# Sparse-attention mixer: the copy of the transposed weights is split between ScalarE and VectorE

**Profile.** One profiled execution on the slowest core, in us unless ns is written; L12 is line 12 of the kernel. 1 busy time (PEld: TensorE's weight loads), 2 busy tenths in 40 slices (PEclk: granted clock), 3 DMA queues, 4 the chain that ended last, 5 costly groups with the idle time before them and its releaser, 6 DMA issues.

```text
span 1822.4 us, 22826 instructions
## 1 busy us (share of the span) xinstructions
PE 1488.3 (82%) x9942; PEld 712.0 (39%) x9942; DVE 457.1 (25%) x978; ACT 261.6 (14%) x551; POOL 80.7 (4%) x140
## 2 busy tenths in 40 slices
PE   9998777999998879999977866877799677676685
PEld 5654443765543434445522212322164222122231
DVE  2441111567411214864300100000043000000001
ACT  1420000137211101164100000000012000000000
POOL 2100000101000000111100000000000000000000
PEclk9999999999999999999988888887899888778887
DMA  8689999998799999596999999999989999999997
GB/s 303 241 354 426 426 427 423 357 379 336 275 394 412 425 425 388 208 412 231 378 430 431 430 431 429 431 430 428 419 355 395 431 430 430 430 430 430 430 427 292
DMA packets 116237, 708.95 MB, mean 389 GB/s; under 512 B 8392, under 2 KB 13496, under 8 KB 75168
## 3 DMA queue, kind: packets, MB, share of 16 engines
q1 hardware_dynamic: 110208, 697.13, 92.6%
q0 software_dynamic: 3680, 7.65, 1.2%
q10 hardware_dynamic: 2240, 2.57, 0.4%
HBM read 706.09 MB, written 1.05 MB: 388 GB/s over the span
## 4 chain that ended last, share of the span: by engine, by line
PE 53%; DMA 38%; DVE 5%; issue 2%; SPq 1%; ACT 1%; POOL 0%; DVEq 0%; ACTq 0%; POOLq 0%
DMA ring<-in_moe_w 16%; DMA work<-in_moe_w 11%; PE pa L911 8%; PE pb L875 8%; DMA ring<-in_moe_w_down 5%; PE acc L1007 3%; PE pa L931 3%; PE acc L1624 3%; PE pb L851 3%; PE acc L1618 2%; PE acc L1524 2%; DMA work<-in_moe_w_down 2%; DMA mod<-in_moe_w 2%; PE acc L1513 2%; DMA work<-in_moe_w_up 1%
## 5 line engine op out<-in xcount | busy, mean ns | idle before, releaser
L875 PE MATMUL pb<-ring,XT 128*32 128x256 f32 (+1 forms) x2400 | 317.1, 524 | 60.3 <-DMA ring<-in_moe_w 55.2
L911 PE MATMUL pa<-ring,work 128*32 128x512 f32 x944 | 208.7, 729 | 65.1 <-DMA ring<-in_moe_w 40.1
L875 PEld LDWEIGHTS pb<-ring,XT 128*32 128x32 f32 x2400 | 98.0, 116 | 218.6 <-issue 103.5
L875 PE MATMUL pb<-work,XT 128*32 128x512 f32 (+1 forms) x672 | 145.7, 569 | 34.1 <-DMA work<-in_moe_w 30.5
L1065 DVE TENSOR_TENSOR work<-work,pb 128x256 f32<-128x256 f32 (+1 forms) x32 | 17.8, 555 | 539.3 <-PE pb L875 445.5
L1007 PE MATMUL acc<-XT,work 128*128 128x512 f32 x256 | 118.5, 606 | 30.7 <-DVE XT L1084 19.4
L931 PE MATMUL pa<-work,HM 128*128 128x128 f32 x896 | 111.3, 285 | 16.2 <-issue 16.2
L931 PEld LDWEIGHTS pa<-work,HM 128*128 128x128 f32 x896 | 110.3, 201 | 31.1 <-issue 31.1
L1016 ACT COPY XT<-pa 128x512 f32<-128x512 f32 x32 | 18.8, 586 | 702.2 <-PE pa L931 695.3
L911 PEld LDWEIGHTS pa<-ring,work 128*32 128x32 f32 x944 | 47.3, 129 | 163.6 <-issue 69.9
L911 PE MATMUL pa<-work 128*32 128x512 f32 x256 | 82.7, 729 | 26.6 <-DMA work<-in_moe_w 22.3
(11 more groups left out here) (432 smaller groups left out, 1738.8 us busy)
## 6 DMA issues: line engine op xcount, KB each, us to landing
ring<-in_moe_w SPq DMA_DIRECT2D x134, 2048.0 KB
work<-in_moe_w SPq DMA_DIRECT2D x43, 2048.0 KB
ring<-in_moe_w_up SPq DMA_DIRECT2D x26, 2048.0 KB
ring<-in_moe_w_gate SPq DMA_DIRECT2D x25, 2048.0 KB
ring<-in_moe_w_down SPq DMA_DIRECT2D x23, 2048.0 KB
ring<-in_w_mod SPq DMA_DIRECT2D x40, 1024.0 KB
mod<-in_moe_w SPq DMA_DIRECT2D x13, 2048.0 KB
work<-in_moe_w_down SPq DMA_DIRECT2D x4, 2048.0 KB
```

The lines of the kernel that those rows point to most:

```text
L875: last = nc.tensor.matmul(hbank[m][j * CAP:(j + 1) * CAP, :], m_xg[:, k, j * CAP:(j + 1) * CAP], slot_of(per * m + j // held)[:, at:at + f ...
L911: last = nc.tensor.matmul(pa[j * CAP:(j + 1) * CAP, h, :], m_ht[:, c, j * CAP:(j + 1) * CAP], slot_of(i)[:, at:at + 512], start=(c == 0), ...
```

**Old kernel.**

| what | value |
|---|---|
| time, median of 3 runs | 1821.72 us (1820.66 to 1822.72) |
| the profiled execution's own time | 1824.42 us |
| span of its profile | 1822.4 us |
| TensorE busy | 1488.3 us (82%) |
| VectorE busy | 457.1 us (25%) |
| ScalarE busy | 261.6 us (14%) |
| HBM traffic | 388 GB/s over the span |
| chain that ended last | TensorE 53%, DMA 38%, VectorE 5%, ScalarE 1% |

**Reference program.**

```python
def nsa_mixer(x, w_in, cmp_pos, w_ck1, w_ck2, w_cv1, w_cv2, gate_b, w_o):
    h = x @ w_in
    q, kc, vc, ks, vs, kw, vw, g = jnp.split(h, NSA_SPLITS, axis=-1)
    ...
    o_cmp, p_cmp = nsa_compressed(q, k_cmp, v_cmp)
    sel_idx = nsa_select_blocks(p_cmp)
    o_slc = nsa_selected(q, kv(ks), kv(vs), sel_idx)
    o_win = nsa_window(q, kv(kw), kv(vw))
    gates = jax.nn.sigmoid(g + gate_b).reshape(B, S, NSA_BRANCHES, NSA_GROUPS, NSA_HPG, 1)
    o = gates[:, :, 0] * o_cmp + gates[:, :, 1] * o_slc + gates[:, :, 2] * o_win
    return o.reshape(B, S, C_MIX) @ w_o
```

**Patch.** For the sparse attention the copy of the transposed weights out of PSUM is done in two parts. ScalarE copies the first bank (columns 0 to 511) of each item, VectorE the second (256 or 512 columns), behind its normalising of item i-1. VectorE's loop gets one iteration more for the last copy. Each part adds one to the semaphore, and TensorE waits for both. The other two attentions stay as they are, but for counts that are offset by 16.

```diff
+        CAUSAL = dict(shared_copy=False, e=t_e, ...)
+        WHOLE = dict(shared_copy=False, e=t_e, ...)
+
+        def copied(ph, sp, j):
+
+            return ph.att0 + (16 if ph.kind == "gqa" else 0) + (2 if sp["shared_copy"] else 1) * (j + 1)
 
         def att_tensor(pe, ph, sp):
...
                     if j >= 1:
-                        pe.wait_ge(s_ptc, n0 + j)
+                        pe.wait_ge(s_ptc, copied(ph, sp, j - 1))
...
                 if j >= 0:
-                    pe.wait_ge(s_ptc, n0 + j + 1)
+                    pe.wait_ge(s_ptc, copied(ph, sp, j))
...
         def att_scalar(act, ph, sp):
...
-                    w = sp["width"](j)
+                    w = 512 if sp["shared_copy"] else sp["width"](j)
                     nc.scalar.copy(sp["pt"][:, j % 2, 0:w], acc[:, 1, 0:w]).then_inc(s_ptc, 1)
...
         def att_vector(dve, ph, link, sp):
...
-            for i in range(n + 1):
+            for i in range(n + (2 if sp["shared_copy"] else 1)):
...
-                if j >= 0:
+                if 0 <= j < n:
                     dve.wait_ge(s_exp, n0 + j + 1)
...
                     last.then_inc(s_norm, 1)
+                j = i - 2
+                if sp["shared_copy"] and j >= 0:
+                    dve.wait_ge(s_pt, n0 + j + 1)
+                    if j >= 2:
+                        dve.wait_ge(s_pv, n0 + j - 1)
+                    w = sp["width"](j)
+                    v.tensor_copy(sp["pt"][:, j % 2, 512:w], acc[:, 1, 512:w]).then_inc(s_ptc, 1)
                 if sp["extra_vector"]:
                     sp["extra_vector"](dve, i)
...
+            more = dict(CAUSAL, shared_copy=True)
+            return dict(more, scores=scores, values=values, more_blocks=more_blocks, ...)
```

More of the change, by code:

```diff
@@ L1485, in s_banks @@
             return (pa, pb)[i % 2]
-        CAUSAL = dict(e=t_e, more_blocks=None, width=lambda i: 6 * P, rows=[(0, 0, P), (P, 2, TOK)], blocks=[(0, 0), (P, P), (2 * P, 512), (3 * P, 512 + P), (512, TOK), (512 + P, 512 + TOK)])
-        WHOLE = dict(e=t_e, more_blocks=None, width=lambda i: 8 * P, rows=[(0, 0, 512)], blocks=[(b * P, b * P) for b in range(8)])
+        CAUSAL = dict(shared_copy=False, e=t_e, more_blocks=None, width=lambda i: 6 * P, rows=[(0, 0, P), (P, 2, TOK)], blocks=[(0, 0), (P, P), (2 * P, 512), (3 * P, 512 + P), (512, TOK), (512 + P, 512 + TOK)])
+        WHOLE = dict(shared_copy=False, e=t_e, more_blocks=None, width=lambda i: 8 * P, rows=[(0, 0, 512)], blocks=[(b * P, b * P) for b in range(8)])
         def pair_rows(v, lo, w):
             return v.rearrange("p (u c) -> p u c", u=2)[:, :, lo:lo + w]
+        def copied(ph, sp, j):
+            return ph.att0 + (16 if ph.kind == "gqa" else 0) + (2 if sp["shared_copy"] else 1) * (j + 1)
         def att_tensor(pe, ph, sp):
@@ L2414, in values @@
                         yield dst[u], n_vc[r, g, :], weights[r, 6 * P:8 * P], False, True
-            return dict(CAUSAL, scores=scores, values=values, more_blocks=more_blocks, width=lambda i: (6 + i % 2 * 2) * P, masked=True,
+            more = dict(CAUSAL, shared_copy=True)
+            return dict(more, scores=scores, values=values, more_blocks=more_blocks, width=lambda i: (6 + i % 2 * 2) * P, masked=True,
                         per_pair=2, extra=extra, extra_vector=extra_vector, out=lambda n: (XT[:, n, :], acc[:, 0, 0:TOK]),
```

**Predicted.** The prediction took TensorE to bound the loop up to about 432 us and VectorE the four iterations behind. Terms of +2.6 and +0.3 us made a 2.9 us delay, reaching the end nearly whole: likeliest 1824.6 us, range 1821.5 to 1827.5.

**Effect.** About level: a run takes 0.18% more time than it did.

| what | before | after |
|---|---|---|
| time, median of 22 runs each, run beside one another | 1822.43 us | 1826.18 us |
| ratio after to before, 95% interval | | 1.0018 (1.0012 to 1.0024), +3.3 us (+2.2 to +4.4) |
| span of the profile | 1822.4 us | 1824.0 us |
| VectorE busy, instructions | 457.1 us, 978 | 464.3 us, 994 |
| ScalarE busy | 261.6 us | 256.8 us |

The kernel became slower by a small, clear amount. The two medians differ by 3.75 us, inside the interval of the ratio. VectorE got 16 copies and its busy time grew by 7.2 us, ScalarE's fell by 4.8 us.

The account below looks back on a forecast made before the run.

Parts of the forecast that it names:

- The stretch up to 432 us is free: Loop iterations with modulation blocks: TensorE the limit at about 4.9 us; VectorE's added copy fits with some 0.9 us spare.
- ScalarE's saving buys nothing: Sparse-attention loop: ScalarE's copy of 1.01 us shrinks, but gains no time, as ScalarE isn't in the chain.
- The way to the other side: All sixteen iterations: shorter ScalarE copy releases transposes and exponentials 0.2 us earlier each, giving 1818.5 us; faster by over 0.2%: 0.06.
- Four iterations at 0.66 us, +2.6 us: Iterations from about 433 to 445 us, no modulation block: VectorE full, each copy adds about 0.66 us, together +2.6 us.
- The last iterations, +0.3 us: Last three iterations, with output projection: they last 3.7 to 4.1 us, VectorE would need 3.9, so +0.3 us.
- Nearly all of it reaches the end: Behind the loop: the weight stream waits for ring places TensorE frees, so the 2.9 us delay reaches the end nearly whole.

**Why the prediction was right in its direction, with two terms of the wrong size.**

**The cause.** The loop of sixteen items is read in three parts: up to the mask add of item 9 (with the eight iterations in which TensorE also multiplies a modulation block), from there to the mask add of item 13 (four iterations with neither a modulation block nor output projection), and from there to ScalarE's last copy of heads (with output projection). VectorE's half of the copy delays the loop by 2.10 us in the traces, in two ways. In the four iterations of the middle part VectorE sets the pace once it has the copy, and its own work costs 1.39 us there: with equal work on VectorE, which nobody waited for, that part took 14.13 us, beside 14.14 after the change and 12.75 before. In the last part, where TensorE sets the pace, 0.71 us come from the hand-over: TensorE's next transposes overwrite the bank, so they wait for VectorE's copy, which stands behind the normalising of the next item. With the work but no hand-over this part took 19.56 us, with the hand-over 20.36, before 19.65.

**The stretch up to 432 us is free.** The prediction said that TensorE is the limit there, at about 4.9 us an iteration, and that the copy fits with 0.9 us to spare. Right in the main: the part from item 0's mask to item 9's took 38.23 us before and 38.22 after. With the shared copy for items 0 to 6 alone it took 38.21 us, the other two parts 12.74 and 19.66 us, as before, and the time ratio was 1.0004 (0.9995 to 1.0013). The room was smaller than said, as only every second iteration took 4.9 us and the others 4.5. Ahead of item 4's mask VectorE had waited for 0.62 us, and the copy took up 0.60 of them.

**ScalarE's saving buys nothing.** Right. With ScalarE's shorter copy alone, and the second bank not copied at all, the last two parts took 12.75 and 19.66 us. The way to the other side that was named, 0.2 us an iteration forward, did not occur.

**Four iterations at 0.66 us, +2.6 us.** The prediction took VectorE for full in these iterations and added the whole price of a copy to each. That the delay arises there by VectorE's work was right; the size was wrong, as +1.39 us was measured. Two figures were off. The copies cost VectorE 0.33 and 0.60 us from start to start, 0.465 in the mean, not a duration and a gap (0.66). And VectorE had not been full: two of its iterations took 3.08 us, the other two 3.29 and 3.30, at 3.19 in the mean. In the latter it waited some 0.2 us for TensorE's scores, as the chain of the kernel before shows:

```profile
435.97 0.87 PE acc L1513 x6
...
438.23 0.88 PE pb L1505 x8
...
439.13 0.04 DVE pb L1566
```

From the end of one normalising (435.93) to the mask at 439.13 the chain ran through TensorE's transposes, values and scores, and not through VectorE. The copy fills this wait. The row of item 13's mask at 445.51 showed no bracket of idle time, and the prediction took that for none at all; but the multiply ahead of it, from 444.34 for 1.03 us, ended at 445.37, and an operation that has nothing to wait for starts 0.08 us before such an end. Four times (3.08 + 0.465 - 3.19) is 1.42 us, which fits the 1.39.

**The last iterations, +0.3 us.** Too low: 0.71 us was measured. The prediction compared VectorE's busy time with the iteration (3.9 us beside 3.7 to 4.1) and left out the wait. In the kernel after, TensorE's transposes came late behind VectorE's copy in two places. By the end of item 11's transposes TensorE was 0.3 us further from item 13's mask than before (446.30 less 445.51, and 447.41 less 446.32), and by the end of item 14's it was 0.7 us (457.72 before, 459.23 after). With the shared copy for the last five items alone the delay of this part was 0.65 us, and the chain read: normalise to 456.32, copy 0.61 us, transposes at 457.07. In the kernel before, ScalarE had copied item 13's weights from 454.38 to 455.39, 1.7 us ahead of the transposes that overwrite them (457.06), which the chain shows straight behind TensorE's own work.

**Nearly all of it reaches the end.** Right, as far as the interval tells. With 24 more reductions on VectorE in the four iterations the loop grew by 16.3 us over before, and the time by 18.4 us (15.7 to 21.1). The prediction's reason, that the weight stream waits for ring places which TensorE frees behind the loop, was not tested.

**The sum.** +2.9 us was forecast, the loops of the traces differ by 2.10 us, and the time by 3.3 us (2.2 to 4.4). Of the terms one was 1.2 us too high and the other 0.4 too low, so with both put right the prediction's own working gives 2.1 us. That the forecast came nearer to the measured 3.3 than this is luck. The 1.2 us between the loop's 2.1 and the ratio's 3.3 are not located. In the two traces the rest of the span behind the loop differs by 0.1 us. None of the eight kernels changes anything in that rest but the counts that are waited for, and it lasts 1355.1 to 1357.6 us in their traces. An interval that starts at 2.2 us leaves little or nothing to explain, but does not prove that there is nothing.

**The duration of a copy.** The Trainium skill, VectorE: DVE Perf Modes, in its section The TRN2 errata, has 120 cycles plus one per element at 0.96 GHz for a VectorE operation from PSUM to SBUF that no faster mode speeds up. As an estimate from that page of the Trainium skill this gives 658 ns for 512 elements and 392 for 256. The traces have 685 and 416 ns, some 25 ns more, and in what the loop feels 600 and 330; the measurement decides. The same page of the Trainium skill, in its section The DRAIN you can't avoid, says that a next operation which is not held starts earlier than the end of the one ahead. The traces agree: the mask started 0.08 us before the shown end of the copy.

**What to carry to other kernels.**

Before work moves from one engine to another, ask for each kind of iteration which engine sets its pace: here the copy was free in the iterations with a modulation block, cost 1.4 us by its work in the four behind them, and in the last ones 0.7 us by a wait. Cost an added operation by start to start from a row of neighbours, and look for the idle time it can fill by subtracting ends from starts, also where the row shows none. And ask who waits for the buffer that a copy frees: here ScalarE freed it 1.7 us before it was needed, and VectorE, with other work ahead of the copy, just too late.

**What the runs showed of the hardware.**

With six VectorE reductions of 512 columns in a row, the operation behind them started 3.56 us after the first one, which is 0.59 us each, while the mean duration of one in the rows is 0.675 us. 24 of them made the loop 14.16 us longer (48.66 less 34.50), again 0.59 each. So for such operations on VectorE the sum of the durations in the rows overstates by about 14% what a run of them takes.
